# Recurrence operands: four bank pairs and spread copies in the products stage, turned values stored in rows of both heads

## What was changed

In the rate stage: the turned values are stored with one DMA per slot in rows that hold both heads (two per slot before), the first 4 of 11 pairs of slots are copied out of PSUM by DVE and the other 7 by ACT, one behind each of its first 7 items; the bonus products go ahead of the rest of DVE's work, the bonus and gate matmuls stand on PE between the fourth and the fifth pair, and ACT's copies of the gate stand at its end. The bias of the backward rate is added by ACT's activation and not by a matmul. POOL multiplies two of the four keys of the first third already at this stage's end. In the products stage: slots 0 to 14 rotate over four pairs of banks (the pairs for r among them), PE waits for each feature tile of the first third by itself, POOL puts its multiplications behind the slot's operands, the block copies of the first two groups are done two a slot in two slots, and those of the last group by ACT, POOL and DVE together.

```diff
 def load_turned_v(eng, g, n):
     for h in range(2):
-        eng.dma_start(g.x_ring[n % X_RING][HALVES[1 - h], h, :, :], g.v_turn_dram[n, HALVES[1 - h]].rearrange("p (f t) -> p f t", f=FT)
+        eng.dma_start(g.x_ring[n % X_RING][HALVES[1 - h], h, :, :], g.v_turn_dram[n, :, h, :].rearrange("p (f t) -> p f t", f=FT)
...
-    RING, LEAD, V_RING, V_EARLY = 3, 2, 3, 3
+    RING, LEAD, V_RING, V_ON_DVE = 3, 2, 3, 4
+    GROWN_EARLY = 2
...
                         for t in range(slots):
-                            for h in range(2):
-                                sp.dma_start(g.v_turn_dram[n + t, HALVES[1 - h]], v_turn[p % V_RING][HALVES[t], h, :, :].rearrange("p f e -> p (f e)")
-                                             ).then_inc(v_stored[p % V_RING], 16)
+                            sp.dma_start(g.v_turn_dram[n + t].rearrange("p h n -> p (h n)"), v_turn[p % V_RING][HALVES[t], :, :, :].rearrange("p h f e -> p (h f e)")
+                                         ).then_inc(v_stored[p % V_RING], 16)
...
+                    for f in range(GROWN_EARLY):                                              # gpsimd, end of the rate stage
+                        pool.wait_ge(grown, 3 * f + 1)
+                        nc.gpsimd.tensor_tensor(of_slots(kd, 3 * f), of_slots(kd, 3 * f), by_slot(of(grow, 3 * f)), ALU.mult)
...
-                        mm(own_ps[f % 2][:, 0:OWN], a2[HALVES[1], fc], g.hida_back[HALVES[1], :], start=True, stop=False)
-                        mm(own_ps[f % 2][:, 0:OWN], a0_back[:, fc], ones[:, :], start=False, stop=True).then_inc(back_done, 1)
-
-                    pe.wait_ge(floored, NI)
-                    for f in range(FT):
-                        ...                                                                   # gate matmuls, ahead of all pairs
-                    last.then_inc(gate_done, 1)
+                        mm(own_ps[f % 2][:, 0:OWN], a2[HALVES[1], fc], g.hida_back[HALVES[1], :], start=True, stop=True).then_inc(back_done, 1)
...
                         last.then_inc(v_turned, 1)
-                    ...                                                                       # bonus matmuls, behind all pairs
+                        if p == V_ON_DVE - 1:
+                            pe.wait_ge(sig_z, NI)
+                            pe.wait_ge(sig_a, NI)
+                            pe.wait_ge(with_r, 1)
+                            for f in range(FT):
+                                mm(tail_ps[f][:, 0:OWN], g.const("heads"), back[:, f, :], start=True, stop=True).then_inc(bonus_done, 1)
+                            pe.wait_ge(floored, NI)
+                            for f in range(FT):
+                                fc = slice(f * P, (f + 1) * P)
+                                mm(gate_ps[f], gate2[:, 0, fc], g.hidg[:, 0, :], start=True, stop=False)
+                                last = mm(gate_ps[f], gate2[0:GL - P, 1, fc], g.hidg[0:GL - P, 1, :], start=False, stop=True)
+                            last.then_inc(gate_done, 1)
...
+                    def keep_late_v(p):                                                       # scalar
+                        act.wait_ge(v_turned, p + 1)
+                        act.wait_ge(v_stored[p % V_RING], 16 * 2 * (p // V_RING))
+                        rows = slice(0, PAIRS[p][1] * PADDED)
+                        nc.scalar.copy(v_turn[p % V_RING][rows, :, :, :].rearrange("p h f e -> p f h e"),
+                                       own_ps[p % 2][rows, :].rearrange("p (f h e) -> p f h e", f=FT, h=2)).then_inc(v_late, 1)
...
-                    act.wait_ge(gate_done, 1)
-                    for f in range(FT):
-                        nc.scalar.copy(g.gate[:, f, :], gate_ps[f])
                     for i in range(NI + 1):
                         if i < NI:
                             invert(i)
                             decays(i)
+                            if V_ON_DVE + i < len(PAIRS):
+                                keep_late_v(V_ON_DVE + i)
                         if i:
                             grows(i - 1)
...
+                    act.wait_ge(gate_done, 1)                                                 # now ACT's last work of the stage
+                    for f in range(FT):
+                        nc.scalar.copy(g.gate[:, f, :], gate_ps[f])
...
-                    for p in range(V_EARLY):                                                  # vector
+                    ...                                                                       # with_k, with_f, with_r (were in item 2)
+                    for p in range(V_ON_DVE):
                         keep_v(p)
                     for i in range(NI):
                         rest(i)
-                        if V_EARLY + i < len(PAIRS):
-                            keep_v(V_EARLY + i)
...
+            banks = lambda n: (in_ps + r_ps)[n % 4] if n < FWD0 else in_ps[n % 2]             # products stage
...
-                        pe.wait_ge(a_grown, grown_for(n))
-                        pe.wait_ge(k_grown, grown_for(n))
-                        if n >= 2:
-                            pe.wait_ge(masked, 2 * (n - 1))
-                            pe.wait_ge(bk_copied, n - 1)
+                        back = 4 if n < FWD0 else 2
+                        if n >= back:
+                            pe.wait_ge(masked, 2 * (n - back + 1))
+                            pe.wait_ge(bk_copied, n - back + 1)
                         for f in range(FT):
+                            if n % SC == 0:
+                                pe.wait_ge(a_grown, grown_for(n, f))
+                                if n or f >= GROWN_EARLY:
+                                    pe.wait_ge(k_grown, grown_for(n, f) - GROWN_EARLY)
...
-                        if m in COMPACT_AT:
-                            grp = COMPACT_AT[m]
-                            for q, quad in enumerate(QUADS):
-                                lo = q % 2 * BLK
-                                nc.scalar.copy(g.own_block[quad, grp, :, :], units[quad, grp * 32:(grp + 1) * 32, lo:lo + BLK])
+                        for grp in range(GROUPS - 1):
+                            q = m - GROUP_SLOTS * (grp + 1)
+                            if q in (0, 1):
+                                for quad in (2 * q, 2 * q + 1):
+                                    compact(nc.scalar.copy, quad, grp)
+                    act.wait_ge(tri_blank, 1)
+                    compact(nc.scalar.copy, 2, GROUPS - 1)
...
                     for n in range(SLOTS):                                                    # gpsimd
-                        for f, b in grow_at.get(n, ()):
-                            nc.gpsimd.tensor_tensor(third(kd, f, b), third(kd, f, b), grow_of(f, b), ALU.mult).then_inc(k_grown, 1)
...
                         nc.gpsimd.tensor_tensor(right_of[n % RING][:, :, 1, :], wide(g.const("same"), 1, (P, FT, PADDED)),
                                                 wide(g.total[:, n, :], 2, (P, FT, PADDED)), ALU.mult).then_inc(si_made, 1)
+                        for f, b in on_pool.get(n, ()):
+                            nc.gpsimd.tensor_tensor(third(kd, f, b), third(kd, f, b), grow_of(f, b), ALU.mult).then_inc(k_grown, 1)
...
+                    pool.wait_ge(masked, 2 * SLOTS)
+                    compact(nc.gpsimd.tensor_copy, 3, GROUPS - 1)
...
+                    for q in (0, 1):                                                          # vector
+                        compact(nc.vector.tensor_copy, q, GROUPS - 1)
```

More of the change, by code:

```diff
@@ L1102, in _ @@
                     for p, (n, slots) in enumerate(PAIRS):
-                        sp.wait_ge(v_copied, p + 1)
+                        if p < V_ON_DVE:
+                            sp.wait_ge(v_copied, p + 1)
+                        else:
+                            sp.wait_ge(v_late, p + 1 - V_ON_DVE)
                         for t in range(slots):
-                            for h in range(2):
-                                sp.dma_start(g.v_turn_dram[n + t, HALVES[1 - h]], v_turn[p % V_RING][HALVES[t], h, :, :].rearrange("p f e -> p (f e)")
-                                             ).then_inc(v_stored[p % V_RING], 16)
+                            sp.dma_start(g.v_turn_dram[n + t].rearrange("p h n -> p (h n)"), v_turn[p % V_RING][HALVES[t], :, :, :].rearrange("p h f e -> p (h f e)")
+                                         ).then_inc(v_stored[p % V_RING], 16)
                     for s in range(V_RING):
-                        sp.wait_ge(v_stored[s], sum(16 * 2 * slots for _n, slots in PAIRS[s::V_RING]))
+                        sp.wait_ge(v_stored[s], sum(16 * slots for _n, slots in PAIRS[s::V_RING]))
                 @block.gpsimd
@@ L1167, in _ @@
                         if p >= 2:
-                            pe.wait_ge(v_copied, p - 1)
+                            if p - 2 < V_ON_DVE:
+                                pe.wait_ge(v_copied, p - 1)
+                            else:
```

(51 more changed lines are left out.)

24 lines of the change are left out of this document (8 added, 16 removed).

## The program it belongs to

```python
def rwkv7_mixer(h, r, k, v, p):
    g = jax.nn.sigmoid(xg @ p['gate_g1']) @ p['gate_g2']            # gate
    kk = (k * p['k_k']).reshape(B, T, H, N)
    kk = kk / jnp.maximum(jnp.linalg.norm(kk, axis=-1, keepdims=True), 1e-12)
    for d in range(2):                                               # both directions
        w = jnp.exp(-DECAY_SCALE * jax.nn.sigmoid(p['decay_w0'][d] + jnp.tanh(xw @ p['decay_w1'][d]) @ p['decay_w2'][d]))
        a = jax.nn.sigmoid(p['aaa_a0'][d] + (xa @ p['aaa_a1'][d]) @ p['aaa_a2'][d])
        kd = k * (1.0 + (a - 1.0) * p['k_a'])
        y_sum = y_sum + wkv7_scan(rh, w, kdh, vh, -kk, kk * ah, reverse=(d == 1))
        bonus = bonus + jnp.sum(rh * kdh * p['r_k'], axis=-1, keepdims=True) * vh
    ...
# in the scan: S = S * wt + (S @ at) * bt + vt * kt ;  y = S @ rt
```

## Where the time went without the edit

| | before |
|---|---|
| time, median of 2 runs | 929.25 us (918.67 and 939.84) |
| the profiled execution's time | 917.1 us |
| its span (slowest core) | 915.3 us |
| spans of the 8 cores | 904.0 to 915.3 us |
| busy share of the span: PE, DVE, ACT, POOL | 83%, 54%, 32%, 31% |
| rate stage, second half (from the first logarithm to the last r operand) | 347.3 to 387.7 us |
| products stage (first to last instruction) | 388.6 to 467.3 us |
| granted PE clock, 350 to 400 us | 0.50 to 0.62 |
| granted PE clock, 400 to 460 us | 0.59 to 0.81 |

### One profiled run, no edit

The page is one execution under the profiler, slowest core; times in us unless marked ns, Lnnn a source line. Parts: engine busy times, 40 slices in busy tenths (PEclk is TensorE's granted clock), DMA queues, the critical chain, the costliest instruction groups (busy, mean ns, idle before and its releaser), DMA issues. The chain is left out here.

```text
span 915.3 us, 15127 instructions; the slowest of 8 cores (904.0 to 915.3 us)
## 1 busy us (share of the span) xinstructions
PE 758.1 (83%) x5882; PEld 670.0 (73%) x5882; DVE 490.8 (54%) x917; ACT 291.3 (32%) x621; POOL 280.1 (31%) x424
## 2 busy tenths in 40 slices
PE   2879999999997897256757557787888999999998
PEld 2879999999997344145624335587676799999998
DVE  5966958768611454877648899765334341111100
ACT  5530112110211476548664124422333442000000
POOL 0001423324100461585126888640333201101000
PEclk9979999999999795556768866755555999999999
DMA  6521244242421501234352000101567347676671
GB/s 184 154 70 47 86 110 129 71 147 87 145 56 45 148 1 48 73 143 191 147 180 97 23 1 0 69 3 28 156 213 246 138 141 243 217 227 216 197 220 45
DMA packets 42931, 108.53 MB, mean 119 GB/s; under 512 B 5316, under 2 KB 20244, under 8 KB 42616
## 3 DMA queue, kind: packets, MB, share of 16 engines
q1 hardware_dynamic: 34148, 99.61, 34.2%
q10 hardware_dynamic: 8712, 7.95, 2.7%
HBM read 85.68 MB, written 21.86 MB: 117 GB/s over the span
## 5 line engine op out<-in xcount | busy, mean ns | idle before, releaser
L161 PE MATMUL proj_bank_ps<-proj_x_parts,proj_wl 128*128 128x352 f32 x480 | 157.8, 329 | 21.7 <-DVE proj_x_parts L556 15.7
L162 PE MATMUL proj_bank_ps<-proj_x_parts,proj_wh 128*128 128x352 f32 x480 | 156.6, 326 | 0.0
L163 PE MATMUL proj_bank_ps<-proj_x_parts,proj_wh 128*128 128x352 f32 x480 | 156.2, 325 | 0.0
L161 PEld LDWEIGHTS proj_bank_ps<-proj_x_parts,proj_wl 128*128 128x128 f32 x480 | 91.4, 191 | 23.0 <-DVE proj_x_parts L556 16.0
L1810 PE MATMUL ffn_bank_ps<-ffn_n,late_w 128*128 128x174 f32 x704 | 104.5, 310 | 0.0
L1810 PEld LDWEIGHTS ffn_bank_ps<-ffn_n,late_w 128*128 128x128 f32 x704 | 104.2, 189 | 0.0
L163 PEld LDWEIGHTS proj_bank_ps<-proj_x_parts,proj_wh 128*128 128x128 f32 x480 | 91.5, 191 | 0.0
L162 PEld LDWEIGHTS proj_bank_ps<-proj_x_parts,proj_wh 128*128 128x128 f32 x480 | 91.5, 191 | 0.0
L341 ACT CAST proj_wh<-proj_w 128x1024 fp32r<-128x1024 f32 x32 | 33.1, 1047 | 156.7 <-DVE proj_w L444 59.6
L428 POOL TENSOR_TENSOR proj_left<-proj_raw,proj_taps 128x348 f32<-128x348 f32 (+1 forms) x28 | 23.2, 828 | 178.9 <-DVE proj_raw L472 122.1
L1354 PE MATMUL slot_inner_ps<-slot_right,ops_a_kd 64*128 64x128 f32 x336 | 36.8, 385 | 38.5 <-POOL slot_right L1395 19.2
(11 more groups left out here) (315 smaller groups left out, 1485.3 us busy)
## 6 DMA issues: line engine op xcount, KB each, us to landing
proj_w<-in_w_in SPq DMA_DIRECT2D x24, 512.0 KB, 3.8
late_w<-in_w_gate SPq DMA_DIRECT2D x22, 512.0 KB, 4.4
late_w<-in_w_up SPq DMA_DIRECT2D x22, 512.0 KB, 4.3
left_scratch<-slot_left SPq DMA_DIRECT2D x21, 512.0 KB, 2.6
early_room<-left_scratch SPq DMA_DIRECT2D x21, 512.0 KB, 3.9
late_w<-in_w_down SPq DMA_DIRECT2D x16, 512.0 KB, 4.3
late_w<-in_w_out SPq DMA_DIRECT2D x8, 512.0 KB, 5.1
prep_k<-in_x SPq DMA_DIRECT2D x6, 528.0 KB, 10.2
```

Source lines behind the costliest of these rows:

```text
L161: nc.tensor.matmul(out, ll, rh, start=start, stop=False)
L162: nc.tensor.matmul(out, lh, rl, start=False, stop=False)
L163: return nc.tensor.matmul(out, lh, rh, start=False, stop=stop)
```

## A guess before measuring

It took the program as serial, with the fullest engine, ACT, pacing slots 0 to 14 once four pairs were there. Products stage 16 us less and rate stage 1 us lost made 15 less than 918.7: 904 us, 8 in 10 between 894 and 918.

## On the chip

New time over old: 0.9919, so faster.

The kernel after the change takes 0.9919 of the time of the one before, with a 95% interval of 0.9897 to 0.9941, both run alternately on the same chip. The median of all 14 executions after is 910.59 us, of 12 before 920.51 us; some executions of either kernel have one slower die, the ratio leaves those out, and of the 918.5 us that are the median of the others before, it makes 7.4 us less. The forecast was 15 less. The profiled execution after took 910.16 us (span 908.4) against 917.1 (915.3).

A forecast was written before the change was run, and what follows sets the result against it.

The forecast's parts named there:

- Four pairs, 6.5 us less: Products stage, slots 0 to 14: with four bank pairs the fullest engine sets the pace, 2.3 us a slot against 2.7.
- The forecast's counter-case: ACT's fifth-pair wait and seven copies lose 8 us; PE's lower clock keeps slots at 2.6, leaving 8 gained: 919 us.
- Opening, 4.5 us less: Products stage, before the first mask: two of POOL's four multiplications done earlier and PE waiting tile by tile save 4.5 us.
- Last six slots, 3 us: Products stage, last six slots: two pairs stay, but the block copies that stalled them are spread, 3 us less.
- the close, 2 us: Products stage, end: the closing block copies, 4.2 us, go to three engines: 2 us.
- Rate stage, 1 us lost: First item some 4 us earlier, second later behind bonus and gate matmuls, DVE wins most back: net 1 us lost.
- the 12 forecast: Rate stage, first to second item: fifth pair waits for bonus and 7.6 us of gate matmuls; second at about 364 us.
- the premise that a gain in these stages shows in the end nearly whole: Both stages lie in the middle of a serial program, so their losses or gains show in the end nearly whole.
- its forecast 16: Products stage: opening, slots 0 to 14, last six slots and closing block copies together save 16 us.

The follow-up runs named there:

- five tiles: The kernel after the change with five tiles for left in place of three, so masks and copies wait for the store five slots back; ratio to before 0.9910.
- the products stage alone: The kernel before the change with the changed products stage and POOL's two early multiplications, the rate stage otherwise as before; ratio to before 0.9948.

## Review

### Why the forecast of 15 us came out as 7

The main cause: the four bank pairs, which were to make slots 0 to 14 of the products stage 6.5 us shorter, brought nothing. The stretch, from DVE's first mask of slot 0 to that of slot 15, takes 40.4 us before and 40.5 after (core means), and with two pairs put back into the changed kernel 39.6. The pace there hardly hung on the number of pairs. ACT's copies take 1.96 us a slot and its block copies 4.2 us: between its last copy of slot 0 and that of slot 14 it is busy for 30.4 of 36.9 us before and of 36.0 after, and with those block copies taken out 36.0 became 32.0. In slots 1 to 3, where DVE multiplies keys besides masking, DVE has no pause after the change, and a slot takes 2.4 to 2.6 us.

Point by point:

- **Four pairs, 6.5 us less: wrong.** The step that failed was to read the interval from slot 0's first mask to slot 15's as fifteen equal slots of 2.7 us that wait for a free pair of banks, and to let them fall to 2.3. Part of that interval is no pace: slot 15, the first of the six that keep two pairs, may not start before ACT's copies of slot 13 in either kernel, and from that copy's end to slot 15's first mask 2.9 us pass before and 3.9 after. What remained above ACT's and DVE's own work was small. Against the kernel with two pairs put back, four pairs shortened the way to ACT's last copy of slot 13 by 1.0 us, from 34.2 to 33.2, on the six cores on which no multiplication of DVE took 5.6 us (last section). The 1.0 us was lost again from there to slot 15's first mask, 3.9 us against 2.9, with slot 15's products at the lower clock on all cores. More tiles for the stored operand turned DVE's waits for stores, 3.95 us, into waits for PE; slots 0 to 14 took 40.9 us. The forecast's counter-case, slots that stay at 2.6 us, came near, but not for its reason, PE's lower clock: in these slots PE waits for ACT's copies.
- **Opening, 4.5 us less: the right mechanism, mis-sized.** Two of POOL's four multiplications done earlier, and PE waiting tile by tile, brought 3.7, of which 0.7 are a memset that the change moves out of the opening and the forecast did not count. POOL's two remaining multiplications take 2.58 us and not the 2.4 of half of 4.85, and the operands of the slot, 0.48 and 0.94 us on the slowest core, now stand ahead of them. Nor were the early multiplications free: beside them DVE's last work of the rate stage takes 2.61 us and not 1.82, and the products stage begins 0.8 us later behind the last item.
- **Last six slots, 3 us, and the close, 2 us: right in kind, 2.0 and 1.2.** The block copies that stalled the six slots are spread, but DVE still waits for PE there, 2.41 us before the last slot, whose products take 2.08 and 1.84 us at the lower clock. At the close DVE's two block copies take 2.24 us.
- **Rate stage, 1 us lost: wrong in sign.** The stage won 2.6 us, and 3.7 alone, with the products stage as before and without POOL's early multiplications; the ratio was 0.9942 then. The first item does start 3.9 us earlier, as forecast, counted from the backward rate's first matmul, and ACT does wait behind the gate. But that wait was sized with gate matmuls at 0.95 us for two records. In the profile after most of them ran at 0.46 to 0.56 on six of the cores, at a granted clock of 1.0, and the second item came 4.8 to 6.2 us behind the first there; on the two with the clock at 0.5 it came 8.9 behind. The mean is 6.2, not the 12 forecast. The eleven items from the second on took 19.5 us against 24.4, 1.77 us each, with neither the copies of values (0.69 us each) nor the bonus products on DVE between them.
- **A wait that the forecast did not see.** ACT waits at the top of its program for the bias column and the gate's weights, so its first work comes 4.8 us after the barrier and not 2.3, up to 6.4 on the slowest core. With the wait moved to its use the first work came 1.9 us after the barrier and the rate stage took 81.2 us against 83.8. In the time of the whole kernel that gain could not be told from none (0.9908 against 0.9919).

The sum by core means: 2.6 from the rate stage and 6.9 from the products stage, less 1.6 elsewhere, are 7.9; the measured ratio says 7.4. So the premise that a gain in these stages shows in the end nearly whole held for some 8 of 9.5 us. Term by term, the products stage fell 9.1 us short of its forecast 16, and the rate stage came out 3.6 above its own; that the two errors ran against each other is luck. The products stage takes 72.0 us whether the rate stage is changed or not; the rate stage takes 82.7 us alone and 83.8 together, and 0.8 of the 1.1 between them are POOL's early multiplications. The ratios alone, 0.9942 and 0.9948, would make 0.989 together; 0.9919 was measured, and the intervals do not tell whether the two differ.

### What to carry to other kernels

Before more buffers are put between engines, add up what each engine does in that stretch, its occasional work too: where one engine is busy for 30 of 36 us and another for much of the rest, deeper rings only move waits along. An interval between two events holds its hand-overs as well as its pace, so divide only the part that repeats, and read the step from slot to slot in the timeline. Read each new wait in a diff for what it holds up, above all one ahead of an engine's first instruction.

### What the runs showed of the hardware

The attention, which no kernel here changes, takes 162 to 165 us on some cores and about 168 on others, to the recurrence's first instruction. The difference begins in one place: a dense run of matmuls some 128 us into it, at full clock on some cores, at the lower one on others. In the kernel after, core 2 and then core 4, first the timeline of PE, then 6 us of each core from the start of that run by windows (busy time and count of PE, PEld, DVE, ACT, POOL, then the granted clock, DMA share and GB/s):

```profile
585.59 2.21 PE L785 MATMUL att_turn_ps<-att_am,att_values 116*128 116x87 f32 x18 [0.93 <-ACT att_cols L906]
...
587.91 4.02 PE L785 MATMUL att_turn_ps<-att_am,att_values 116*128 116x87 f32 x18 [0.93 <-ACT att_cols L906]
```

```profile
585.40:591.40 6.00, 5.25 (x155) 4.90 (x155) 5.93 (x7) 1.20 (x4) 5.06 (x4) 1.00 0.01 3
...
587.00:593.00 6.00, 5.09 (x60) 4.96 (x62) 5.93 (x7) 1.04 (x4) 4.90 (x4) 0.58 0.00 0
```

The same eighteen records take 2.21 us on one core and 4.02 on the other; these 1.8 us are a part of the 4.5 by which the attention is longer on core 4, the rest follows behind them. The granted clock is 1.00 (2.4 GHz) throughout on core 2 and 0.58 on core 4, where it fell to 1.2 GHz as this run began; on core 2 it fell only after the run's end. About 168 us occur on 2 of 8 cores before and on none with the rate stage alone; where the products stage is as changed, on 3 after, 5 with the products stage alone, 7 with two pairs, 3 with five tiles, and 4 each with the wait late and without the block copies. So an earlier stage that ends sooner can meet the clock less well later on, and the time, set by the slowest core, shows a gain of some us only in part. The counts, 2 of 16 cores against 26 of 48, suggest that the changed products stage makes the slower case more frequent, but one profile of each kernel doesn't show why, nor that it would come out so again.

The same holds for slot 15. Its products with the pairs and with r, on core 1 before and then on core 6 after, PE's rows and then the window that holds them:

```profile
434.06 1.16 PE L1354 MATMUL slot_inner_ps<-slot_right,ops_a_kd 64*128 64x128 f32 x16 [0.80 <-ACT slot_left L1374]
...
435.03 1.04 PE L1359 MATMUL slot_with_r_ps<-solved_r_ops,ops_a_kd 64*128 64x64 f32 x16
```

```profile
429.43 2.08 PE L1370 MATMUL slot_inner_ps<-slot_right,ops_a_kd 64*128 64x128 f32 x16 [3.58 <-ACT slot_left L1390]
...
431.26 1.84 PE L1375 MATMUL slot_with_r_ps<-solved_r_ops,ops_a_kd 64*128 64x64 f32 x16
```

```profile
434.00:436.10 2.10, 2.04 (x34) 2.00 (x35) 1.01 (x3) 2.01 (x6) 0.28 (x1) 1.00 0.65 256
...
429.40:433.10 3.70, 3.67 (x34) 3.70 (x36) 0.54 (x2) 2.55 (x7) 0.00 (x0) 0.50 0.66 257
```

From ACT's last copy of slot 13 to slot 15's first mask 2.2 us pass on core 1 before, at a granted clock of 1.00, and 3.86 on all eight cores after, at 0.50. In these two rows PE had stood idle for 0.80 us and for 3.58.

One DVE instruction has two durations. It is the first multiplication for the last third of the keys, here on core 2 and then on core 6 after:

```profile
403.04 5.62 DVE L1425 TENSOR_TENSOR ops_a_kd<-ops_a_kd,prep_k 128x406 f32<-128x406 f32 x1
...
408.39 1.37 DVE L1425 TENSOR_TENSOR ops_a_kd<-ops_a_kd,prep_k 128x406 f32<-128x406 f32 x1
```

It took 5.6 us on 10 of the 40 cores profiled with four pairs and at most 1.4 on the other 30 and on the 24 with two; slots 0 to 14 then take some 3.5 us more (43.1 against 39.6 in the kernel after). What makes it long is open.
